# Expert blocks of a decoder layer: rows land directly in the transposed buffer, and the hidden rows are transposed on TensorE

## What was changed

The rows are loaded straight into `xg`, and the next load is issued once TensorE has transposed them. The transposes go to two PSUM banks, and their scale and shift is split: five columns of blocks on VectorE, three on ScalarE, each in one operation. The hidden rows are transposed as a whole on TensorE (`inner_T`, behind `outer`) and copied out of PSUM by ScalarE, so `inner` reads its weight columns in their own order. One weight load (`load_matrix(2, 0)`) waits for the second row load instead of the scatter.

```diff
-        xg_in = blkbuf[BT:2 * BT, 0:D]
...
-            sp.wait_ge(s_scat, 16 * 2 * TT)
+            sp.wait_ge(s_xg, 32)
             load_matrix(2, 0)
...
             def xg_load(g):
-                act.dma_start(xg_in, xs[bass.ds(g * BT, BT), :]).then_inc(s_xg, 16)
+                act.dma_start(xg, xs[bass.ds(g * BT, BT), :]).then_inc(s_xg, 16)
+
+            def xg_T(g):
+
+                for k in range(3):
+                    m = nc.scalar.activation(xgT[:, 5 + k, :], banks[5][:, k * BT:(k + 1) * BT], ACT.Identity,
+                                             scale=mod_col[:, 21 + k:22 + k], bias=mod_col[:, 29 + k:30 + k])
+                m.then_inc(m_xa, 1)
 
             def block_of_rows(g):
                 act.wait_ge(m_h1, g + 1)
                 nc.scalar.activation(silu, banks[0][:, 0:HB], ACT.Silu).then_inc(m_si, 1)
-                act.wait_ge(m_cp, g + 3)
-                xg_load(g + 3)
+                act.wait_ge(m_xt, g + 2)
+                xg_load(g + 2)
+                xg_T(g + 1)
+                act.wait_ge(m_ht, g + 1)
+                nc.scalar.activation(hT, banks[6][:, 0:P], ACT.Copy).then_inc(m_hT, 1)
...
-            def rows_in(g):
-                dve.wait_ge(s_xg, g * 16 + 16)
-                if not (isinstance(g, int) and g == 0):
-                    dve.wait_ge(m_xt, g)
-                nc.vector.tensor_copy(xg, xg_in).then_inc(m_cp, 1)
-
             def xg_T(g):
                 dve.wait_ge(m_xt, g + 1)
-                nc.vector.tensor_tensor(xgT, banks[4][:, 0:KD * BT].rearrange("p (k r) -> p k r", k=KD),
-                                        mod_col[:, 16:24].unsqueeze(2).broadcast_to([P, KD, BT]), ALU.mult).then_inc(m_sc, 1)
-                dve.wait_ge(m_sc, g + 1)
-                nc.vector.tensor_tensor(xgT, xgT, mod_col[:, 24:32].unsqueeze(2).broadcast_to([P, KD, BT]), ALU.add).then_inc(m_xv, 1)
-
-            def hmid_T(g):
-                dve.wait_ge(m_h, g + 1)
-                nc.vector.transpose(hT, hmid).then_inc(m_hT, 1)
+                for k in range(5):
+                    m = nc.vector.tensor_scalar(xgT[:, k, :], banks[4][:, k * BT:(k + 1) * BT], mod_col[:, 16 + k:17 + k],
+                                                mod_col[:, 24 + k:25 + k], ALU.mult, ALU.add)
+                m.then_inc(m_xv, 1)
...
             def xg_T():
                 for k in range(KD):
-                    m = nc.tensor.transpose(banks[4][:, k * BT:(k + 1) * BT], xg[:, k * P:(k + 1) * P], ident[0:BT, 0:BT])
+                    at0 = (k % 5) * BT
+                    m = nc.tensor.transpose(banks[4 + k // 5][:, at0:at0 + BT], xg[:, k * P:(k + 1) * P], ident[0:BT, 0:BT])
                 m.then_inc(m_xt, 1)
 
             def inner(slot, g):
+                pe.wait_ge(m_xa, g + 1)
                 pe.wait_ge(m_xv, g + 1)
                 for k in range(KD):
-                    w = exp_w13[slot][:, :, k, :].rearrange("p m (c h a) -> p m c h a", h=NT, a=BT)
                     if k == KD - 1:
-                        pe.wait_ge(m_cp, g + 2)
+                        pe.wait_ge(s_xg, g * 16 + 32)
                     for h in range(NT):
-                        mm = nc.tensor.matmul(banks[0][h * BT:(h + 1) * BT, 0:2 * HB], xgT[:, k, :], w[:, :, :, h, :],
+                        mm = nc.tensor.matmul(banks[0][h * BT:(h + 1) * BT, 0:2 * HB], xgT[:, k, :], exp_w13[slot][:, :, k, h * HB:(h + 1) * HB],
                                               start=(k == 0), stop=(k == KD - 1))
                 mm.then_inc(m_h1, 1)
...
+            def inner_T(g):
+                pe.wait_ge(m_h, g + 1)
+                nc.tensor.transpose(banks[6][:, 0:P], hmid, ident[:]).then_inc(m_ht, 1)
+
             def stage_of(g, slot, slot_before, uses):
                 pe.wait_ge(e_w13[slot], uses * 32)
-                pe.wait_ge(m_h, g)
                 inner(slot, g)
                 xg_T()
                 pe.wait_ge(e_w2[slot], uses * 16)
                 outer(g - 1, slot_before)
+                inner_T(g)
```

More of the change, by code:

```diff
@@ L181, in decoder_layer @@
         xg = blkbuf[0:BT, 0:D]
-        xg_in = blkbuf[BT:2 * BT, 0:D]
-        xgT = blkbuf[:, D:D + KD * BT].rearrange("p (k r) -> p k r", k=KD)
+        xgT = blkbuf[:, D:D + KD * BT].rearrange("p (k n) -> p k n", k=KD)
         silu = blkbuf[:, 2 * D:2 * D + HB]
@@ L340, in decoder_layer @@
         m_xt = sem("m_xt")
+        m_xa = sem("m_xa")
         m_xv = sem("m_xv")
-        m_cp = sem("m_cp")
-        m_sc = sem("m_sc")
+        m_ht = sem("m_ht")
         m_hT = sem("m_hT")
@@ L685, in block_of_rows @@
                 nc.scalar.activation(silu, banks[0][:, 0:HB], ACT.Silu).then_inc(m_si, 1)
-                act.wait_ge(m_cp, g + 3)
-                xg_load(g + 3)
+                act.wait_ge(m_xt, g + 2)
[3 more added lines that the diff above has]
+                nc.scalar.activation(hT, banks[6][:, 0:P], ACT.Copy).then_inc(m_hT, 1)
             act.wait_ge(s_scat, 16 * 2 * TT)
             xg_load(0)
-            for g in range(2):
-                act.wait_ge(m_cp, g + 1)
-                xg_load(g + 1)
+            act.wait_ge(m_xt, 1)
+            xg_load(1)
+            xg_T(0)
             act.wait_ge(t_gs, 1)
@@ L697, in _ @@
                 block_of_rows(g)
-            act.wait_ge(s_xg, total * 16 + 48)
+            act.wait_ge(s_xg, total * 16 + 32)
             nc.scalar.activation(ssq2, ssq2, ACT.Copy)
@@ L1207, in _, with rows_out, block_of_rows @@
                 ch(nc.vector.tensor_tensor(wab[:, b * TT:(b + 1) * TT], wab[:, b * TT:(b + 1) * TT], wsum, ALU.mult))
-            def rows_in(g):
-                dve.wait_ge(s_xg, g * 16 + 16)
-                if not (isinstance(g, int) and g == 0):
-                    dve.wait_ge(m_xt, g)
-                nc.vector.tensor_copy(xg, xg_in).then_inc(m_cp, 1)
             def xg_T(g):
                 dve.wait_ge(m_xt, g + 1)
-                nc.vector.tensor_tensor(xgT, banks[4][:, 0:KD * BT].rearrange("p (k r) -> p k r", k=KD),
-                                        mod_col[:, 16:24].unsqueeze(2).broadcast_to([P, KD, BT]), ALU.mult).then_inc(m_sc, 1)
-                dve.wait_ge(m_sc, g + 1)
-                nc.vector.tensor_tensor(xgT, xgT, mod_col[:, 24:32].unsqueeze(2).broadcast_to([P, KD, BT]), ALU.add).then_inc(m_xv, 1)
-            def hmid_T(g):
-                dve.wait_ge(m_h, g + 1)
-                nc.vector.transpose(hT, hmid).then_inc(m_hT, 1)
-            def rows_out(y):
+                for k in range(5):
+                    m = nc.vector.tensor_scalar(xgT[:, k, :], banks[4][:, k * BT:(k + 1) * BT], mod_col[:, 16 + k:17 + k],
+                                                mod_col[:, 24 + k:25 + k], ALU.mult, ALU.add)
+                m.then_inc(m_xv, 1)
+            def rows_out(y, upto):
+                dve.wait_ge(m_y, upto)
                 nc.vector.tensor_tensor(y, banks[2][:, 0:DN], gate2_part[:], ALU.mult).then_inc(m_ye, 1)
-            def hidden(g):
+            def block_of_rows(g):
                 dve.wait_ge(m_si, g + 1)
-                if not (isinstance(g, int) and g == 0):
-                    dve.wait_ge(m_hT, g)
                 nc.vector.tensor_tensor(hmid, silu, banks[0][:, HB:2 * HB], ALU.mult).then_inc(m_h, 1)
                 xg_T(g + 1)
[L1236 to L1241, removed]
             nc.vector.memset(y_last[0][0:1, 0:1], 0.0).then_inc(m_ye, 1)
-            rows_in(0)
             xg_T(0)
[L1246 to L1249, removed]
+            block_of_rows(0)
             dve.wait_ge(t_gs, 1)
@@ L1252, in _ @@
             for g in range(1, 3):
-                block_of_rows(g, y_sb[(g - 1) % 2])
+                block_of_rows(g)
+                rows_out(y_sb[(g - 1) % 2], g)
             with dve.Fori(1, pairs - 1) as m:
[L1255 to L1261, removed]
-            last = dve.value_load(block_start[0:1, NE + 2:NE + 3], min_val=MIN_BLOCKS * NE - 1, max_val=MAXB)
[L1263 to L1269, removed]
+                block_of_rows(m * 2 + 1)
+                dve.wait_ge(s_ys[0], m * 16)
+                rows_out(y_sb[0], m * 2 + 1)
+                block_of_rows(m * 2 + 2)
+                dve.wait_ge(s_ys[1], m * 16)
+                rows_out(y_sb[1], m * 2 + 2)
+            block_of_rows(pairs * 2 - 1)
+            last = dve.value_load(block_start[0:1, NE + 2:NE + 3], min_val=MIN_BLOCKS * NE - 1, max_val=MAXB)
+            rows_out(y_last[0], last)
+            rows_out(y_last[1], last + 1)
             for i in range(TT):
@@ L1636, in expert @@
                     stage_of(g, slot, slot, uses)
-            pe.wait_ge(m_cp, 1)
+            pe.wait_ge(s_xg, 16)
             xg_T()
@@ L1642, in _ @@
             xg_T()
+            inner_T(0)
             pe.wait_ge(t_gs, 1)
```

## The computation

```python
def grouped_moe(u, w_router, w1, w3, w2):
    ...
    y = jnp.zeros_like(xt)
    for e in range(N_EXPERTS):
        h = jax.nn.silu(xt @ w1[e]) * (xt @ w3[e])
        y = y + gate[:, e:e + 1] * (h @ w2[e])
    return y.reshape(B, T, D)
```

## The kernel as it stood

| | us |
|---|---|
| median of 3 runs (range) | 745.55 (744.98 to 746.82) |
| profiled execution | 745.55 |
| its span | 743.7 |
| PE busy | 596.7 |
| DVE busy | 342.9 |
| ACT busy | 204.4 |
| L1611 `inner` matmuls, 64 per block: busy | 159.3 |
| L1620 `outer` matmuls, 32 per block: busy | 81.2 |
| L685 table loads of ScalarE, 42: busy | 53.9 |
| L1213 copies of the input rows, 44: busy | 30.3 |

### One profiled run, no edit

One profiled execution on the slowest core, in us unless ns is written; L12 is line 12 of the kernel. 1 busy time (PEld: TensorE's weight loads), 2 busy tenths in 40 slices (PEclk: granted clock), 3 DMA queues, 4 the chain that ended last, 5 costly groups with the idle time before them and its releaser, 6 DMA issues.

```text
span 743.7 us, 15473 instructions
## 1 busy us (share of the span) xinstructions
PE 596.7 (80%) x6189; PEld 356.1 (48%) x6193; DVE 342.9 (46%) x882; ACT 204.4 (27%) x440; POOL 82.5 (11%) x119
## 2 busy tenths in 40 slices
PE   0798999977689999789992089999989878999940
PEld 0544474565356666555441055555555444555520
DVE  4713819233179899952326033333333322333325
ACT  3300100113246767842222012222222211222200
POOL 6001000007100000000000401011111100111122
PEclk9998999987879999999996589999999989999985
DMA  8980957051299500038009729999999999999428
GB/s 332 376 317 7 394 222 274 9 185 52 89 344 232 157 1 1 1 115 339 1 0 332 285 90 315 371 368 376 370 368 371 375 378 380 373 374 374 166 63 310
DMA packets 81436, 176.38 MB, mean 237 GB/s; under 512 B 9426, under 2 KB 26394, under 8 KB 79354
## 3 DMA queue, kind: packets, MB, share of 16 engines
q1 hardware_dynamic: 68592, 152.90, 58.2%
q0 software_dynamic: 8384, 13.97, 5.6%
q10 hardware_dynamic: 4428, 9.07, 3.7%
HBM read 155.16 MB, written 20.71 MB: 236 GB/s over the span
## 4 chain that ended last, share of the span: by engine, by line
DMA 27%; PE 18%; DVE 5%; issue 3%; POOL 2%; SPq 1%; ACTq 0%; ACT 0%; POOLq 0%; DVEq 0%
DMA featT<-expert_rows 16%; DMA pool_sb<-in_moe_w 9%; PE score L1512 7%; PE score L1611 5%; PE score L1620 3%; DVE featT L1213 2%; SPq L461 1%; DMA pool_sb<-expert_rows,idx 1%; POOL expert_rows L776 1%; POOL pool_sb L796 1%; PE bank L1601 1%; DMA expert_rows<-pool_sb,idx 1%; DMA expert_rows<-featT 1%; PE bank L1547 0%; PE bank L1556 0%
## 5 line engine op out<-in xcount | busy, mean ns | idle before, releaser
L1611 PE MATMUL score<-pool_sb,featT 128*32 128x256 f32 x2688 | 159.3, 390 | 21.2 <-DMA pool_sb<-in_moe_w 10.1
L1611 PEld LDWEIGHTS score<-pool_sb,featT 128*32 128x32 f32 x2688 | 87.0, 112 | 90.2 <-issue 20.5
L685 ACT ACT_TABLE_LOAD x42 | 53.9, 1283 | 230.9 <-DVE featT L1213 195.6
L1308 PE MATMUL bank<-pool_sb,featT 128*128 128x512 f32 (+2 forms) x256 | 88.6, 508 | 5.8 <-DVE featT L851 2.6
L1620 PE MATMUL score<-pool_sb,featT 128*32 128x256 f32 x1344 | 81.2, 382 | 3.6 <-DMA pool_sb<-in_moe_w 2.8
L1308 PEld LDWEIGHTS bank<-pool_sb,featT 128*128 128x128 f32 x256 | 49.8, 196 | 43.1 <-issue 35.4
L1233 DVE TENSOR_TENSOR featT<-featT,score 128x128 f32<-128x128 f32 x42 | 12.1, 288 | 118.1 <-ACT featT L685 118.1
L784 POOL DMA_DIRECT2D expert_rows<-featT x42 | 31.7, 755 | 266.6 <-DVE featT L1227 254.5
L1213 DVE COPY featT<-featT 32x1024 f32<-32x1024 f32 x44 | 30.3, 689 | 60.1 <-DMA featT<-expert_rows 59.8
L1512 PE MATMUL score<-pool_sb,featT 128*128 128x512 f32 x128 | 56.9, 597 | 0.0
L1620 PEld LDWEIGHTS score<-pool_sb,featT 128*32 128x32 f32 x1344 | 39.6, 109 | 27.5 <-DMA pool_sb<-in_moe_w 3.1
(11 more groups left out here) (254 smaller groups left out, 636.9 us busy)
## 6 DMA issues: line engine op xcount, KB each, us to landing
pool_sb<-in_moe_w SPq DMA_DIRECT2D x48, 2048.0 KB, 22.4
pool_sb<-in_ada_w SPq DMA_DIRECT2D x16, 1024.0 KB, 6.5
expert_rows<-zeros_f SPq DMA_DIRECT2D x17, 512.0 KB, 6.6
featT<-expert_rows ACTq DMA_DIRECT2D x45, 128.0 KB, 5.5
expert_rows<-featT POOLq DMA_DIRECT2D x42, 128.0 KB, 7.5
pool_sb<-in_ada_w SPq DMA_DIRECT2D x8, 640.0 KB, 11.5
pool_sb<-in_w_out SPq DMA_DIRECT2D x4, 1024.0 KB, 16.7
pool_sb<-in_ada_w SPq DMA_DIRECT2D x8, 384.0 KB, 9.6
```

The lines of the kernel that those rows point to most:

```text
L685: nc.scalar.activation(silu, banks[0][:, 0:HB], ACT.Silu).then_inc(m_si, 1)
L1308: m = nc.tensor.matmul(pj_bank(g, i)[:, 0:n], featT[:, k, i * P:(i + 1) * P], w_stage[:, g % 3, k, 0:n], start=(k == 0), stop=(k == KD - 1))
L1611: mm = nc.tensor.matmul(banks[0][h * BT:(h + 1) * BT, 0:2 * HB], xgT[:, k, :], w[:, :, :, h, :], start=(k == 0), stop=(k == KD - 1))
```

## Measured

Slower: a run takes 1.5% more time than it did.

The changed kernel takes 758.59 us (median of 4 runs, 752.93 to 760.13) against 746.0 us (median of 4, 744.98 to 746.82): ratio 1.0146, 95% interval 1.0115 to 1.0176, so about 1.5% slower. Its profiled execution took 755.66 us, 10.1 us more than that of before. All 21 executions of the changed kernel on record, this one among them, have a median of 756.88 us (752.2 to 760.13), so the growth is more like 10 to 11 us than the 12.6 us between the two medians above.

A forecast was written before the change was run, and what follows sets the result against it. It took the serial row loads on a full DMA as the bound: 35 blocks at 7.05 us (246 us) plus four at 6.2 us, ending near 717 instead of 710 us, less 1 or 2 us; 751 us, range 746 to 757 us.

The forecast's parts named there:

- The serial loop of row loads bounds the block: About 447 to 690 us: DMA full, waits mostly through successive input-row loads, 6.44 us per turn; TensorE alone 5.93 us.
- A turn grows by 0.65 us, to 7.05 us: Row loop: reissue after last eight matmuls and eight transposes, about 1.5 us instead of 0.85 us from landing.
- The TensorE transpose and the split evictions hide in that loop: Row loop: hidden-row transpose (about 0.3 us) and evictions on two engines cost nothing; TensorE-bound blocks gain 0.3 us.
- The rival, all added turns vanish into waits for weights, 743 us: Weights stay the bound to the end, only the earlier start counts: about 743 us; faster was given 0.15.
- The sum, 5.5 us slower: Whole kernel: earlier start, 35 blocks at 7.05 us and four at 6.2 us, about 5.5 us slower, 751 us.
- the start: First rows land sooner without a weight matrix beside them, bringing the next weights' release (447.42 us) forward about 2 us.
- 1 or 2 us off: Full-DMA stretch and end: 1 or 2 us less where PE lags, weights pause and rows land faster.

The follow-up runs named there:

- the two kernels with exchanged places: Changed kernel with rows landing in partitions 32 to 63: 758.0 us; kernel before, copy kept, with rows landing in 0 to 31: 746.27 us.

## Afterwards

### Why the direction was right and the size too small

**Main cause.** The landing buffer is freed later. Before, a copy of 0.69 us emptied it, and the next load was issued 0.85 us after the copy could start; with the direct landing the last eight matmuls of the block and eight transposes stand between landing and the next load, 1.43 us from the start of those matmuls to the issue. As each load waits for this and then takes some 5.5 us on a full DMA, the loop of row loads grew from 6.43 us (mean of 37 turns outside long weight waits) to 7.01 us (mean of 39). The direct landing alone, without any other part of the change, took 759.85 us against 747.05 us; the whole change with the copy put back took 747.71 against 747.17 us.

**The serial loop of row loads bounds the block: right.** In the kernel after, the only transfers that TensorE waits for between 446 and 631 us are rows (8.8 us ahead of matmuls, 19.4 us ahead of its weight loads, which overlap them), and no wait for weights is left. Freeing the buffer 0.42 us sooner, by moving TensorE's wait behind the last matmuls, gave back 3.6 us (against the median of all executions) to 5.3 us (against that of the four timed runs), and waits for weights came back.

**A turn grows by 0.65 us, to 7.05 us: right.** Measured 7.01 us as the mean of 39, and 6.98 us over the 33 between the first three and the last three; the release came 0.58 us later. The prediction's own terms, a turn of 6.44 us and 0.65 us more, make 7.09 us.

**The TensorE transpose and the split evictions hide in that loop: right there, a little dearer elsewhere.** Without them, with the direct landing alone, the mean turn was 7.06 us against 7.01 us. Blocks that TensorE bounds take 6.33 us instead of 5.93 us, 0.4 us more and not 0.3. With the copy back, all the rest of the change together costs 0.16% (0.01% to 0.31%).

**The rival, all added turns vanish into waits for weights, 743 us: half true.** 39 turns longer by 0.58 us are 22.6 us. Before, two turns had spent 13.31 + 11.39 - 2 x 6.43 = 11.8 us on waits for weights, which the slower blocks no longer meet. The rest, 10.8 us, is the growth of that stretch (10.7 us); this is the same total split in two, not a second measurement of it. It shows where a wait absorbs and where not: 26 turns up to the 30th block's transposes grew by 4.1 us (180.45 to 184.55), the last 13 turns, behind the last long wait for weights, by 6.6 us (82.17 to 88.80).

**The sum, 5.5 us slower: the step that failed.** The profiled executions lie 10.1 us apart and the timed medians 12.6 us. The prediction's sum mis-sized the start, which it took as 2 us sooner, and put the first turns at the settled length, so their transient at nothing, with 1 or 2 us off where weights would pause. In the profiled execution the last transposes came at 719.75 us, where that sum put them at about 715.5 us. The missing 4.2 us:

- The weights were released 0.9 us sooner, not 2. The rows landed 2 us sooner, and with no copy ahead of them the first transposes started 2.7 us sooner (425.70 instead of 428.41 us). But the first three turns took 8.08 + 6.29 + 6.33 us instead of 7.70 + 5.26 + 5.93 us: 1.8 us given back. Here the evictions are not hidden: `inner` waits 1.43 and then 1.58 us for those on ScalarE, where it had waited 1.07 and 0.97 us for VectorE's.
- The first three turns behind the release took 8.48, 7.90 and 7.27 us, 2.5 us more than three of 7.05. One row load took 7.02 us there, TensorE waited 1.37 us for it, and from 455 to 460 us its granted clock was 0.66: it fell to the lower of its two levels (1.2 and 2.4 GHz) for a part of that stretch, behind that wait, and `outer` took 3.02 us instead of 1.93 us. This was no accident of one execution: in the traces of the four other kernels with direct landing the same load took 6.9 to 7.2 us. It is issued 0.7 us behind the release of the weights, whereas the kernel before issued its load 1.9 us ahead of that release (445.48 and 447.42 us) and had the rows in time. That this order makes the difference fits the rows, but no run changes it alone.
- The 1 or 2 us off did not come: the DMA share stood at about 1.05 up to 695 us, so the rows never found it free before the last blocks.

The transient in the trace of the changed kernel, first from its chain of waits, then from its timeline:

```profile
447.25 7.02 DMA featT<-expert_rows
```

```profile
454.31 0.64 PE L1595 MATMUL score<-pool_sb,featT 128*32 128x256 f32 x8 [1.37 <-DMA featT<-expert_rows]
...
455.49 3.02 PE L1604 MATMUL score<-pool_sb,featT 128*32 128x256 f32 x32
```

The remaining 36 turns took 249.7 us where the sum had 250.4 us, 0.7 us less; with 1.1, 2.5 and about 1.5 us for the three points above, that accounts for the 4.2 us to within rounding. So the settled loop was sized well, and the transient was left out. The profiled execution is also one of the shorter ones: the median of the four timed runs lies 2.9 us above it, that of all 21 executions 1.2 us. Among the 21, two with a mean granted clock of 0.940 and 0.942 took 752.9 and 752.2 us, and eight at 0.925 to 0.928 took 756.7 to 760.1 us. Where the clock is lost in the longer ones is seen in one trace of nearly the same kernel (direct landing in the other partitions, 758.39 us): TensorE waits 2.06 us for rows, and the next `outer` takes 3.44 us instead of 1.93 us. The two turns there took 16.83 us against 14.45 us, which is most of the 2.7 us between the two executions.

```profile
492.44 0.64 PE L1595 MATMUL score<-pool_sb,featT 128*32 128x256 f32 x8 [2.06 <-DMA featT<-expert_rows]
493.01 0.79 PE L1585 MATMUL bank<-ident,featT 32*128 32x32 f32 x8
493.74 3.44 PE L1604 MATMUL score<-pool_sb,featT 128*32 128x256 f32 x32
```

Its granted clock reads 0.84 from 490 to 495 us and 0.82 from 495 to 500 us, where the profiled execution of the changed kernel has 1.00 throughout. That the other long executions lose their time in the same way is argued and not shown.

### What to carry to other kernels

A copy out of a landing buffer can be what keeps the loads going: before removing it, add up landing, release and reissue, and compare that turn with the engine's own turn. Removing 0.69 us from VectorE put 1.25 us of TensorE's work into a loop that had no second buffer. And a sum over turns needs the first turns by themselves: behind the release of the weights a slow row load and a lowered clock cost 2.5 us that no settled turn shows.

### What the hardware showed beside that

- With the issue of the next row load written behind three ScalarE evictions, it did not wait for them: it stood 0.14 us after the start of the first, with 0.64 us of evictions starting behind it. Program order behind such work was not enough to delay an issue on this queue.
- The same 128 KB load of rows lands 2.1 us after its issue at the quickest and takes 5.4 us in the median of all 44 in the changed kernel, most of them beside the weights. By the Trainium skill, page "DMA: Bandwidth & Descriptors", section "Queues, rings and completion order", each DMA engine goes round its queues packet by packet; a load slowed by a neighbour's traffic, as here, agrees with that, though no row shows the single packets' order.
- From 480 to 590 us the full DMA moved 372 to 373 GB/s in the three kernels with the copy and 360 to 365 GB/s in those with direct landing. Rows in and out are 0.26 MB per turn, 41 GB/s at 6.43 us and 37 GB/s at 7.01 us. By queue, half of the fall from the kernel before to the changed one is rows (4.49 to 4.09 MB in the 110 us) and half weights (36.40 to 36.00 MB). Why the full DMA did not fill the room with weights stays open; the two kernels with exchanged places rule out the partitions that the rows land in. The lower rate is not what lengthens the turn: a row load takes 5.5 us in the median of that stretch in both kernels, and in the changed one TensorE waits for no weights there.
